# Dilated attention scores the first query block first, under its own signal, and the begun tiles are turned into other banks

## The edit

The near scores of all groups are made ahead of the far ones, and each of the two blocks raises the signal `d_scored`; VectorE waits for the first before its first pass over near scores and for the second before its first pass over far scores. Only the far scores wait for the copy of the values out of banks 3 and 4. The two begun tiles are turned into banks 1 and 3 instead of 0 and 1. For pair 0, the third tile (bank 0) then waits for no copy, and the first product of the values (banks 3 and 4) waits for both copies of the begun tiles.

```diff
--- before.py
+++ after.py
@@ -100,7 +100,7 @@
 PAIRS_AT = ((4, 5), (6, 7), (2, 3))
 ROWS_AT = {T_FFN0: ((3, 4, 7), (5, 6, 0)), T_DIL: ((4, 5), (6, 7)), T_FFN1: ((0, 1, 5), (4, 3, 0)),
            T_FFN2: ((0, 1, 6, 7), (4, 5, 0, 1)), T_FFN3: ((0, 1, 6, 7), (4, 5, 0, 1))}
-TURNED_AT = {T_FFN0: (1, 2, 3), T_DIL: (0, 1), T_FFN1: (2, 3, 0), T_FFN2: (2, 3, 0, 1), T_FFN3: (2, 3, 0, 1)}
+TURNED_AT = {T_FFN0: (1, 2, 3), T_DIL: (1, 3), T_FFN1: (2, 3, 0), T_FFN2: (2, 3, 0, 1), T_FFN3: (2, 3, 0, 1)}
 BEGUN = {t: len(at[0]) for t, at in ROWS_AT.items()}
 BEGUN_BEFORE = {t: sum(BEGUN[u] for u in ROWS_AT if u < t) for t in ROWS_AT}
 D_NEAR, D_FAR = (1, 5), (3, 6)
@@ -835,9 +835,9 @@
 
                 if u == 1 and pair > 0:
                     pe.wait_ge(d_maxed, 4 * pair - 3)
-                if u == 2:
+                if u == 2 and pair > 0:
                     pe.wait_ge(dqk_copied, NG * pair + 1)
-                else:
+                elif pair > 0:
                     pe.wait_ge(dqk_copied, NG * pair)
                 tiles_product(C_DIL + 6 * pair + u, u % 2)
 
@@ -845,6 +845,8 @@
 
                 if n == 0 and pair > 0:
                     pe.wait_ge(d_maxed, 4 * pair - 2)
+                elif n == 0:
+                    pe.wait_ge(dqk_copied, BEGUN[T_DIL])
                 kts = (range(0, 3), range(3, 6), range(6, 8))[n]
                 rows_product(C_DIL + 6 * pair + 3 + n, 3 * P, kts, xt, [psum[:, 3, 0:3 * P], psum[:, 4, 0:3 * P]],
                              n == 0, n == 2)
@@ -859,16 +861,17 @@
             def d_scores(pair, par):
 
                 pe.wait_ge(dqk_copied, NG * (pair + 1))
-                pe.wait_ge(d_copied, pair + 1)
                 if pair > 0:
                     pe.wait_ge(d_pt, 2 * pair)
                 qk = [dqk[64 * hh:64 * hh + 64, par] for hh in range(2)]
                 for g in range(NG):
                     for hh in range(2):
-                        mm(d_far(hh, g), qk[hh][:, g, 0, P:SEQ], qk[hh][:, g, 1, :], True, True)
+                        ins = mm(d_near(hh, g), qk[hh][:, g, 0, 0:P], qk[hh][:, g, 1, 0:P], True, True)
+                ins.then_inc(d_scored, 1)
+                pe.wait_ge(d_copied, pair + 1)
                 for g in range(NG):
                     for hh in range(2):
-                        ins = mm(d_near(hh, g), qk[hh][:, g, 0, 0:P], qk[hh][:, g, 1, 0:P], True, True)
+                        ins = mm(d_far(hh, g), qk[hh][:, g, 0, P:SEQ], qk[hh][:, g, 1, :], True, True)
                 ins.then_inc(d_scored, 1)
 
             def d_turn(pair, hh):
@@ -1825,7 +1828,7 @@
                     dve.wait_ge(rows_turned, BEGUN_BEFORE[T_DIL] + u + 1)
                 else:
                     dve.wait_ge(chunk_used, C_DIL + 6 * pair + u + 1)
-                v.tensor_tensor(dqk[:, par, u], psum[:, u % 2, :].rearrange("p (a t) -> p a t", a=2),
+                v.tensor_tensor(dqk[:, par, u], psum[:, TURNED_AT[T_DIL][u] if begun else u % 2, :].rearrange("p (a t) -> p a t", a=2),
                                 rb_dil[:, :].unsqueeze(1).to_broadcast([P, 2, SEQ]), ALU.mult).then_inc(dqk_copied, 1)
 
             def d_scale(pair):
@@ -1846,13 +1849,14 @@
                 dve.wait_ge(dbias_in[par], 16 * 4 * loads)
                 if begun and ahead:
                     d_scale(pair - 1)
-                dve.wait_ge(d_scored, pair + 1)
                 for hh in range(2):
                     bias = dbias[:, par, hh, :]
                     near_at, far_at = D_NEAR[hh] * BANK, D_FAR[hh] * BANK
                     parts = ((slice(0, 3 * P), flat[:, near_at:near_at + 3 * P]),
                              (slice(3 * P, 9 * P), flat[:, far_at:far_at + 6 * P]))
                     for qb, (part, src) in enumerate(parts):
+                        if hh == 0:
+                            dve.wait_ge(d_scored, 2 * pair + qb + 1)
                         col = 2 * hh + qb
                         out = prob1[:, hh, part]
                         step(v.scalar_tensor_tensor(out, src, HD ** -0.5, bias[:, part], ALU.mult, ALU.add))
```

## The program it belongs to

```python
def dilated_branch(q, k, v, dilation, span, bias_table):
    ...
    logits = jnp.einsum('bnqhd,bnkhd->bnhqk', qs, kb).astype(jnp.float32) * (dh ** -0.5)
    ...
    logits = jnp.where(valid[None, :, None], logits + bias[None, None], NEG_INF)
    lse = jax.nn.logsumexp(logits, axis=-1, keepdims=True)
    probs = jnp.exp(logits - lse).astype(v.dtype)
    o = jnp.einsum('bnhqk,bnkhd->bnqhd', probs, vb)
    ...

def dilated_mixer(h, w_qkv, w_o, rel_bias):
    b, s_len, _ = h.shape
    qkv = (h @ w_qkv).reshape(b, s_len, DIL_GROUPS, 3, DIL_HEADS, DIL_HEAD_DIM)
    ...
    alpha = jax.nn.softmax(jnp.stack(lses, axis=0), axis=0)
    o = jnp.sum(alpha[..., None] * jnp.stack(outs, axis=0).astype(jnp.float32), axis=0).astype(h.dtype)
    return o.reshape(b, s_len, DIL_HEADS * DIL_HEAD_DIM) @ w_o
```

## The kernel as it stood

| what | value |
|---|---|
| median time | 1473.3 us |
| the profiled execution: its own time | 1471.05 us |
| the profiled execution: its span | 1469.2 us |
| TensorE busy, matmuls | 1432.5 us (98%) |
| VectorE busy | 647.7 us (44%) |
| ScalarE busy | 713.2 us (49%) |
| GpSimd busy | 1058.5 us (72%) |
| chain that ended last | PE 91%, DVE 5%, ACT 2%, issue 1% |
| TensorE clock granted | 0.997 of full speed |

### One profiled run, no edit

One profiled execution on the slowest core, in us unless ns is written; L12 is line 12 of the kernel. 1 busy time (PEld: TensorE's weight loads), 2 busy tenths in 40 slices (PEclk: granted clock), 3 DMA queues, 4 the chain that ended last, 5 costly groups with the idle time before them and its releaser, 6 DMA issues.

```text
span 1469.2 us, 22214 instructions
## 1 busy us (share of the span) xinstructions
PE 1432.5 (98%) x9070; PEld 1279.6 (87%) x9070; DVE 647.7 (44%) x1346; ACT 713.2 (49%) x920; POOL 1058.5 (72%) x262
## 2 busy tenths in 40 slices
PE   7899999999999999999999999999999999999997
PEld 6788888889999999888888889898888898898885
DVE  5545555034233222265550345566650566456613
ACT  6775555345444444555553445535453346345540
POOL 5366988966566656769889668758889577588891
PEclk9999999999999999999999999999999999999999
DMA  7475555545665555455555465345565555355560
GB/s 227 157 282 191 184 190 183 200 174 185 191 197 162 190 182 170 167 187 177 201 178 195 172 254 184 115 172 190 183 210 207 216 191 173 115 203 199 179 222 29
DMA packets 64670, 271.19 MB, mean 185 GB/s; under 512 B 6122, under 2 KB 28832, under 8 KB 37953
## 3 DMA queue, kind: packets, MB, share of 16 engines
q1 hardware_dynamic: 39596, 242.22, 47.7%
q10 hardware_dynamic: 24981, 27.61, 5.7%
HBM read 268.68 MB, written 8.21 MB: 188 GB/s over the span
## 4 chain that ended last, share of the span: by engine, by line
PE 91%; DVE 5%; ACT 2%; issue 1%; DMA 0%; SPq 0%; DVEq 0%; ACTq 0%
PE psum L449 87%; PE psum L618 1%; PE psum L881 1%; PE psum L527 0%; DMA h<-x 0%; ACT prob L1288 0%; DVE prob L1780 0%; DVE newton L1526 0%; DVE psum L1685 0%; DVE psum L1695 0%; ACT xt_both L1089 0%; DVE nmax L1782 0%; DVE xt_both L1610 0%; DVE rstd L1529 0%; ACT probT L1294 0%
## 5 line engine op out<-in xcount | busy, mean ns | idle before, releaser
L441 POOL TENSOR_TENSOR w_lo<-raw,w_hi 128x2048 fp32r<-128x2048 f32 (+2 forms) x248 | 1045.2, 4229 | 370.7 <-ACT w_hi L1071 370.4
L1071 ACT ACTIVATE w_hi<-raw 128x2048 fp32r<-128x2048 f32 (+2 forms) x248 | 432.7, 1754 | 146.1 <-DMA raw<-w_tail 89.7
L449 PE MATMUL psum<-xt_both,w_hi 128*128 128x512 f32 (+1 forms) x2272 | 497.1, 341 | 0.8 <-DVE dqk L1828 0.8
L449 PEld LDWEIGHTS psum<-xt_both,w_hi 128*128 128x128 f32 x2272 | 382.3, 190 | 41.1 <-issue 1.3
L449 PE MATMUL psum<-xt_both,w_lo 128*128 128x256 f32 x1728 | 318.9, 282 | 0.0
L449 PE MATMUL psum<-w_hi,xt_both 128*128 128x256 f32 (+3 forms) x1328 | 316.4, 328 | 1.5 <-DVE xt_both L1610 1.4
L449 PEld LDWEIGHTS psum<-xt_both,w_lo 128*128 128x128 f32 x1728 | 265.7, 191 | 11.6
L449 PEld LDWEIGHTS psum<-w_hi,xt_both 128*128 128x128 f32 x1328 | 229.0, 190 | 17.2 <-issue 2.6
L449 PE MATMUL psum<-w_lo,xt_both 128*128 128x256 f32 (+3 forms) x664 | 210.9, 325 | 0.0
L449 PEld LDWEIGHTS psum<-w_lo,xt_both 128*128 128x128 f32 x664 | 126.0, 190 | 7.0
L1159 ACT ACTIVATE lanes<-lanes 128x256 f32<-128x256 f32 x88 | 36.8, 418 | 166.6 <-DVE lanes L1647 107.8
(11 more groups left out here) (212 smaller groups left out, 1335.5 us busy)
## 6 DMA issues: line engine op xcount, KB each, us to landing
raw<-w_tail SPq DMA_DIRECT2D x156, 1024.0 KB, 4.9
raw<-w_dil SPq DMA_DIRECT2D x24, 1024.0 KB, 4.9
raw<-w_mix SPq DMA_DIRECT2D x24, 1024.0 KB, 4.8
raw<-w_dil SPq DMA_DIRECT2D x16, 576.0 KB, 3.7
bias_tiles<-bias_rows ACTq DMA_DIRECT2D x1, 6912.0 KB
gbuf<-gain_rows ACTq DMA_DIRECT2D x12, 512.0 KB, 5.3
dbias<-bias_tiles ACTq DMA_DIRECT2D x16, 384.0 KB, 6.1
raw<-w_dil SPq DMA_DIRECT2D x8, 384.0 KB, 4.5
```

The source lines that it names most:

```text
L441: nc.gpsimd.tensor_tensor(w_lo[:, s, 0:width], raw[:, s, 0:width], w_hi[:, s, 0:width].bitcast(F32), ALU.subtract).then_inc(lo_split, 1)
L449: return nc.tensor.matmul(dst, lhsT, rhs, start=start, stop=stop)
L1071: nc.scalar.activation(w_hi[:, s, 0:width], raw[:, s, 0:width], ACT.Copy).then_inc(hi_split, 1)
```

## A guess before measuring

TensorE, 98% busy, was taken to bound the kernel, with three waits of 3.5 us in all in the dilated layer; 0.9 + 0.7 + 1.4 = 3.0 us gained gives 1470.3 us, 8 times in 10 within 1469.3 to 1471.6.

## Timing with the edit

The edit hardly moved the run time (-0.22%).

Over 20 runs each, the changed kernel took 1468.42 us (median; 1466.49 to 1470.77) and the kernel before 1472.01 us (1469.83 to 1473.46). The ratio is 0.9978 with a 95% interval of 0.9971 to 0.9984: 3.2 us less (0.0022 of 1472.01), between 2.4 and 4.3; the two medians lie 3.6 us apart. The interval of the ratio, 0.16% to 0.29% less, holds 0.2%, so whether the change is worth more than 0.2% stays undecided. The kernel before thus stands at 1472.0 us here; the 1473.3 us known before were the median of its first three runs.

The account below looks back on a forecast made before the run.

Parts of the forecast that it names:

- the bank of the third tile: Pair 0: third tile waited 0.81 us for the copy out of bank 0; nothing holds it now, about 0.9 us with restart.
- the near scores under the copy of the values: Pair 0: scores waited 1.29 us for ScalarE's copy; near scores, a third of 2.23 us, run during it, gaining 0.7 us.
- nothing in the steady pairs: Six steady pairs between show no TensorE wait, so VectorE's gain there from earlier near scores is worth nothing.
- The feared restart in the middle of the scores: New order or mid-scores wait costs TensorE 0.5 us in each of eight pairs: 4 us against 3, time 1474.3 us.
- the projection's wait: After the last pair's scores: VectorE's near maxima end about 600.6, before far scores (600.7); the whole wait goes, 1.4 us.
- the absolute time: Whole kernel: 1470.3 us, 8 times in 10 within 1469.3 to 1471.6; faster by over 0.2% 0.48, within 0.2% 0.50.

## Afterwards

### Why the prediction was right and wrong

The prediction was that the change removes or shortens three waits of TensorE, worth 0.9, 0.7 and 1.4 us, 3.0 us in all, leaves everything else, and so brings 1473.3 us to 1470.3. The gain came nearly so: the ratio of 0.9978 (0.9971 to 0.9984) is 3.2 us, and the trace shows 1.06 + 0.77 + 1.29 = 3.12 us in the same three places. The time did not: at 1468.42 us it lies below the range foreseen, since the time from which the gain was subtracted was too high.

**The main cause.** TensorE is busy for 98% of the span and the change takes no work from it, so only its waits can be won: 3.5 us of them in the dilated layer, of which 0.3 us is left. The largest term is at the end of the layer: the output projection needs a bank of near scores, and VectorE frees it with the signal of their maximum. With the near scores first and signalled by themselves, VectorE begins 1.06 us after the scores' start instead of 2.35 us, and the wait of 1.36 us vanishes. With the order kept and the early signal left unused, the wait was back at 1.36 us and the ratio at 0.9988 instead of 0.9978; as the intervals of these two ratios overlap (0.9978 to 0.9997 and 0.9971 to 0.9984), it is the wait in the trace that shows it.

**Right in kind, a little small: the bank of the third tile.** Foreseen was that this tile, which waited for a copy out of its bank, starts at once when the early tiles lie in other banks, worth 0.9 us: the 0.81 us of idle time and an allowance of 0.1 us for a restart, which no row gave. The interval shrank by 1.06 us, 0.25 more than the idle time. With the banks alone changed, the tile began 0.36 us after the last transposes instead of 1.41, and no later wait grew. The Trainium skill, "Perfetto Trace Analysis", section "Matmuls", says that independent groups should rotate through different banks so that one's evacuation overlaps the next one's matmuls; the trace agrees here, where the 0.81 us of idle time went as soon as the banks differed.

**Right: the near scores under the copy of the values.** Foreseen was 0.7 us, from the near scores' third of the columns, for making them while ScalarE still copies the values; it gave 0.77. With the copy awaited ahead of all scores, the 1.29 us of idle time were back.

**Right: nothing in the steady pairs.** The stretch from pair 1's first tile to the last scores took 225.06 us before and 225.07 after. VectorE is earlier there too (in pair 1 its near pass began 0.99 us after the scores instead of 2.28), and TensorE does not wait for it. The feared restart in the middle of the scores, 0.5 us in each pair, did not show.

**Off in size: the projection's wait.** Foreseen was that the output projection's whole wait goes, 1.4 us, with the near scores done 0.7 us into the block and their maximum 2.1 us in. At pair 0 the twelve near products took 0.94 us in the timeline; at the last pair VectorE started 1.06 us in, and its maximum ended 2.20 us in, at 600.12 us (599.57 + 0.55). TensorE began at 600.23, where the scores' own pace (2.16 us, 373.45 - 371.29 before) would have let it begin at 600.08. So 1.29 us were won and 0.15 left.

**Wrong: the absolute time.** The step that failed is the one that subtracted 3.0 us from 1473.3 and gave a range of 1469.3 to 1471.6 around the result. The measured 1468.42 lies 0.9 us under that range. The gain was nearly right, the base was not: 1473.3 was the median of three runs, all between 1472.84 and 1473.36, while 20 runs of the same kernel reach from 1469.83 to 1473.46 with a median of 1472.01. From 1472.01 the same step gives 1469.0 us, and a range of the same widths, 1468.0 to 1470.3, would have held the result. Of the miss of 1.9 us the base makes 1.3; the other 0.6 is that the two medians lie 3.6 us apart and not 3.0, which the interval of 2.4 to 4.3 us allows. The range of 2.3 us was narrower than the 3.6 us over which 20 runs of the kernel before spread, and three runs that agreed did not show that spread. The profile before already held the warning: its own execution took 1471.05 us, 2.3 us under the median of the three.

Much of the spread goes with TensorE's clock. Sorted by the mean granted clock of each execution (medians in us, number of runs in brackets; the runs of the kernel before are the 25 that were made with the experiments):

| mean granted clock | before | after |
|---|---|---|
| 0.995 | 1473.01 (2) | 1469.95 (7) |
| 0.996 | 1473.45 (10) | 1468.42 (4) |
| 0.997 | 1471.17 (10) | 1467.98 (6) |
| 0.998 | 1469.89 (3) | 1466.71 (3) |

Across the clocks each kernel moves by about 3 us, as much as the change gives; at 0.995, 0.997 and 0.998 the two columns differ by 3.1, 3.2 and 3.2 us, which is the sum of the three waits. At 0.996 they differ by 5.0, with only four runs after. The clock is not all of the spread: at 0.997 alone the kernel before reaches from 1469.13 to 1471.99 us. Nor does it make the gain: 7 of 20 runs after had the lowest clock, 0.995, against 2 of 25 before.

### What to carry to other kernels

Where one engine is busy nearly all the time, list its waits in the stretch that a change touches: the change here was worth what it took from those, and earlier work of another engine between them was worth nothing. A large read of several banks can be split, with a signal for the part whose bank is wanted first; at the projection the order without its signal gained nothing (a wait of 1.36 us before and with the order alone). For a gain of a few tenths of a per cent, foresee the ratio and take the absolute time's spread from many runs, or widen the range by what single executions show; and compare traces by intervals around the change, since a whole span carries the noise of every clock event.

### What the runs showed of the hardware

After a wait of 2.00 us (1.99 in one profile) near 1245 us, at the end of the last mixer, the granted clock fell to 0.50 of full speed (1.2 of 2.4 GHz) in five of the six profiles and held in the sixth, with the same instructions ahead of it. Where it fell, the products behind the wait took 7.29 to 7.34 us instead of 5.70: 1.6 us for one event. The same wait of 2.00 us in the mixer before (at about 940 us) was followed by 5.70 or 5.71 us in all six.

At the start of the span the first products of 512 columns take 0.63 us each and then 0.39, and the turn came at about 12.5 us in the profile before and about 15 us in the one after. That profile was 1.21 us late by the long run of products at 150 us, of which 0.25 us was the landing of the input (9.45 and 9.20 us for the first transposes of it). A pair of such products took 1.05 us ahead of the turn and 0.62 behind it, as 1.06 at a granted clock of 0.50 near 1248 us and 0.62 at 1.00. The PEclk column shows 1.00 for the start in both profiles, so the length of the products has to be read there. The Trainium skill, "TensorE: Matmul & The Clock Gate", Part 1, says that the engine starts throttled, that activity releases it, and that the number of slow matmuls at a kernel's start varies from run to run. This case's traces agree: the turn came at 12.5 us in one and at 15 us in the other.
